# Finer weaving of weight products, an opening in another order, and evictions that stay in PSUM

## What was changed

At the start x is loaded in two pairs with the first two weight pieces between them, the small vectors come from one array packed ahead (later constants likewise), and squares come ahead of the copies of weights, into a scratch buffer. In each norm head one tile of each pair is scaled by ScalarE instead of VectorE, and the transposed halves are finished first half first for both tiles. Relu of the index products, the feed-forward's square, the gates and the output sums work in place in PSUM; the feed-forward's sum goes into x at the last group but one as well. Beside the index products, GLA and both attentions of block one each sweep is cut into two half sweeps of one slice. Shown is the core; the other in-place evictions and the packing of later constants are left out.

```diff
 
+    def halved(fill):
+
+        return [x for step in fill for x in (("front", *step[1:]), step)]
+
     def norm_head(stage, first, then=[]):
 
         two = lambda kind, pair: [(kind, stage, 2 * pair), (kind, stage, 2 * pair + 1)]
@@ -115,11 +119,11 @@
         last = line[-4:]
         if last and all(x[0] == "sweep" for x in last):
             del line[-4:]
-            line.extend(last[0:1] + stats(0) + last[1:3] + two("turn", 0) + last[3:4] + stats(1))
+            line.extend(stats(0) + last[0:3] + two("turn", 0) + last[3:4] + stats(1))
             line.extend(first[0:3] + two("turn", 1) + first[3:4] + then + first[4:])
         else:
-            line.extend(stats(0) + [("columns",)] + two("turn", 0) + stats(1))
-            line.extend(first[0:1] + two("turn", 1) + first[1:4] + [("constants",)] + then + first[4:])
+            line.extend(stats(0) + [("columns",)] + two("stats", 1) + two("turn", 0) + [("scale", stage, 1)])
+            line.extend(first[0:2] + two("turn", 1) + first[2:4] + [("constants",)] + then + first[4:])
 
     if 1 in blocks:
         for l in range(layers):
...
-            weave(idx, U("bk", C_BK, 512, tok()))
+            weave(idx, halved(U("bk", C_BK, 512, tok())))
             line.append(("rstd", l, "bk"))
...
+            weave(gla, halved(U("gz", C_GZ, 512, tok())))
             out = lambda t: [("gla_out", l, t), ("y_tok", l, "a", t)]
...
+            weave(attention("b"), halved(U("cq", C_CQ, 512, tok()) + U("ck", C_CK, 512, tok())))
             line.append(("rstd", l, "cq"))
...
-            weave(attention("c"), branch(1))
+            weave(attention("c"), halved(branch(1)))
...
             sp.dma_start(cf[:], a["cf"]).then_inc(const_loaded, mark(const_loaded, by=16))
-            for t in range(TILES):
-                sp.dma_start(xm[:, t], a["x"][0, t * P:(t + 1) * P, :]).then_inc(x_loaded, mark(x_loaded, by=16))
-            for (name, l), r in COLS.items():
-                src = {"norm_g": "norm_g", "dsa_q": "dsa_qn_g", "dsa_k": "dsa_kn_g", "diff_q": "diff_qn_g",
...
-            note("consts", const_loaded)
-            for t in range(TILES):
-                note(("x", ("n", 0), t), x_loaded)
-            for t in range(TILES):
-                if 1 not in blocks:
-                    note(("x", ("a", 0), t), x_loaded)
+            first_stage = ("n", 0) if 1 in blocks else ("a", 0)
+            for pair, sem in enumerate((first_x_loaded, x_loaded)):
+                for t in (2 * pair, 2 * pair + 1):
+                    sp.dma_start(xm[:, t], a["x"][0, t * P:(t + 1) * P, :]).then_inc(sem, mark(sem, by=16))
+                for t in (2 * pair, 2 * pair + 1):
+                    note(("x", first_stage, t), sem)
+                if pair == 0:
+                    load_weights(0)
+                    load_weights(1)
+            sp.dma_start(rows[0:N_COLS, :], a["rows"]).then_inc(const_loaded, mark(const_loaded, "consts", by=16))
+
...
+            fronts = {step for step in line if step[0] == "front"}
             for step in line:
                 kind = step[0]
-                if kind == "sweep":
-                    sweep(*step[1:])
+                if kind == "front":
+                    sweep(*step[1:], halves=(0,))
+                elif kind == "sweep":
+                    sweep(*step[1:], halves=(1,) if ("front", *step[1:]) in fronts else (0, 1))
...
-                    pe.wait_ge(dve_result, at("xn", stage, t))
+                    pe.wait_ge(act_result if t % 2 == 0 else dve_result, at("xn", stage, t))
...
-            while made[0] < SPLIT and 1 in blocks:
-                high(made[0])
-                made[0] += 1
...
                 elif kind == "stats":
                     _, stage, t = step
+                    opening = made[0] < SPLIT
                     act.wait_ge(*place("x", stage, t))
-                    if t >= 2:
+                    if t >= 2 and not opening:
                         act.wait_ge(product, at("turned", ("turn", stage, t - 2), 1))
-                    act.activation(xn[:, t % 2], xm[:, t], ACT.Square, accum_out=stat[:, 7, t:t + 1])\
+                    if t >= 2 and opening:
+                        act.wait_ge(act_result, at("ss", stage, t - 2))
+                    squared = scr[:, 2 * (t % 2):2 * (t % 2) + 2].rearrange("p a n -> p (a n)") if opening else xn[:, t % 2]
+                    act.activation(squared, xm[:, t], ACT.Square, accum_out=stat[:, 7, t:t + 1])\
                         .then_inc(act_result, mark(act_result, ("ss", stage, t)))
+                    if opening and t % 2 == 1:
+                        for g in range(2):
+                            high(made[0])
+                            made[0] += 1
+                    if opening and t == TILES - 1:
+                        act.wait_ge(act_result, at("ss", stage, t))
+                elif kind == "scale":
+                    _, stage, pair = step
+                    act.wait_ge(dve_result, at("root", step))
+                    act.activation(xn[:, 0], xm[:, 2 * pair], ACT.Copy, scale=nsm[:, 3, 0:1])\
+                        .then_inc(act_result, mark(act_result, ("xn", stage, 2 * pair)))
                 elif kind == "turn":
                     _, stage, t = step
-                    h32 = [ps[:, bank_of.get((step, hb), 0)].rearrange("p (c n) -> p c n", c=4) for hb in range(2)]
-                    for hb in range(2):
-                        act.wait_ge(dve_result, at("h32", step, hb))
-                        act.activation(hTh[:, 4 * hb:4 * hb + 4, t * P:(t + 1) * P], h32[hb], ACT.Copy)\
-                            .then_inc(act_result, mark(act_result, ("hh", step, hb)))
+                    for hb in range(2 * (t % 2)):
+                        for t2 in (t - 1, t):
+                            st = ("turn", stage, t2)
+                            act.wait_ge(dve_result, at("h32", st, hb))
+                            act.activation(hTh[:, 4 * hb:4 * hb + 4, t2 * P:(t2 + 1) * P],
+                                           ps[:, bank_of.get((st, hb), 0)].rearrange("p (c n) -> p c n", c=4), ACT.Copy)\
+                                .then_inc(act_result, mark(act_result, ("hh", st, hb)))
                 elif kind in ("q_turn", "key_turn"):
                     _, l, m, t = step
                     m = m[0]
@@ -1209,8 +1213,8 @@
                 elif kind == "index":
                     _, l, t, h = step
                     act.wait_ge(product, at("dots", step))
-                    act.activation(scratch(("scr", step))[:, 0:WIDTH[t]], ps[:, bank_of.get(step, 0), 0:WIDTH[t]], ACT.Relu)\
-                        .then_inc(act_result, mark(act_result, ("relu", step), ("free", step)))
+                    b = ps[:, bank_of.get(step, 0), 0:WIDTH[t]]
+                    act.activation(b, b, ACT.Relu).then_inc(act_result, mark(act_result, ("relu", step)))
...
+                    dve.tensor_tensor(b, b, grow[:, c * 512:(c + 1) * 512], ALU.mult).then_inc(dve_result, mark(dve_result))
+                    dve.wait_ge(dve_result, now(dve_result))
+                    dve.tensor_tensor(dst, b, dst, ALU.add)\
+                        .then_inc(dve_result, mark(dve_result, free, *([("x", ("f", l), idx)] if c else [])))
...
-                    dve.tensor_tensor(tmp, b, tmp, ALU.mult).then_inc(dve_result, mark(dve_result, ("relu2", i, s), free))
+                    dve.tensor_tensor(b, b, tmp, ALU.mult).then_inc(dve_result, mark(dve_result, ("relu2", i, s), ("free", key)))
...
+                    dve.tensor_tensor(F[g % 2][1][:, idx, t0:t0 + n], b, F[g % 2][0][:, idx, t0:t0 + n].bitcast(F32), ALU.subtract)\
+                        .then_inc(dve_result, mark(dve_result, free, *([] if mode == "feat0" else [("f", l, g, idx)])))
...
+                    if g == FF_GROUPS - 2:
+                        dve.tensor_tensor(b, b, acc, ALU.add).then_inc(dve_result, mark(dve_result))
+                        dve.wait_ge(dve_result, now(dve_result))
+                    dve.tensor_tensor(b, b, grow2[:, c * 512:(c + 1) * 512], ALU.mult).then_inc(dve_result, mark(dve_result))
                     dve.wait_ge(dve_result, now(dve_result))
                     stage = ("a", l + 1) if l + 1 < layers else "end"
-                    dve.tensor_tensor(dst, dst, tmp, ALU.add)\
-                        .then_inc(dve_result, mark(dve_result, ("free", key), *([("x", stage, idx)] if c else [])))
+                    fin = c and g == FF_GROUPS - 1
+                    dve.tensor_tensor(dst, b, dst, ALU.add)\
+                        .then_inc(dve_result, mark(dve_result, free, *([("x", stage, idx)] if fin else [])))
...
-                    for k in range(2):
-                        t = 2 * pair + k
-                        dve.wait_ge(dve_result, at("guess", step, 3, k))
-                        dve.tensor_scalar(xn[:, t % 2], xm[:, t], y[:, k:k + 1], -1.0 / 8192.0, ALU.mult, ALU.mult)\
```

(135 more changed lines are left out.)

17 lines of the change are left out of this document (removed).

## The computation

```python
def first_block(x, ...):
    for l in range(DEPTH):                       # DEPTH = 2
        h = _rms(x, norm_g[l])
        proj = h @ w_in[l]                       # 1024 x 9304
        (gq, gk, gv, ga, gz, bq, bk, bv, iq, ik, iw, bz,
         cq, ck, cv, cz, gate) = jnp.split(proj, SPLIT_AT, axis=-1)
        y_a = _gla(gq, gk, gv, ga, ...) * jax.nn.silu(gz)            # gated linear attention
        y_b = _dsa(bq, bk, bv, iq, ik, iw, ...) * jax.nn.silu(bz)    # index scores, top 128 keys, softmax
        y_c = _diff(cq, ck, cv, ...) * jax.nn.silu(cz)               # difference of two softmaxes
        g = jax.nn.sigmoid(gate.reshape(B, T, N_BRANCH, D_MODEL))
        merged = (g[:, :, 0] * (y_a @ w_br[l, 0]) + g[:, :, 1] * (y_b @ w_br[l, 1])
                  + g[:, :, 2] * (y_c @ w_br[l, 2]))
        x = x + merged @ w_out[l]
    return x
```

## Baseline

| what | before |
|---|---|
| median of 3 runs | 2839.28 us (2834.9 to 2841.01) |
| profiled execution, its own time | 2836.87 us |
| span of the profile | 2834.8 us |
| busy TensorE matmul | 2523.5 us, 89% |
| busy VectorE | 1439.2 us, 51% |
| busy ScalarE | 943.5 us, 33% |
| busy GpSimd | 878.7 us, 31% |
| DMA | 256.01 MB, mean 90 GB/s |

### One profiled run, no edit

How to read it: one execution, slowest core, us unless ns; L and a number is a source line. 1 busy time by engine, 2 the same in 40 slices (tenths; PEclk the granted TensorE clock), 3 DMA queues, 4 the chain that set the end, 5 groups by cost and what they waited for, 6 DMA issues and landing times. The chain is left out here.

```text
span 2834.8 us, 34357 instructions
## 1 busy us (share of the span) xinstructions
PE 2523.5 (89%) x12303; PEld 2008.5 (71%) x12303; DVE 1439.2 (51%) x2993; ACT 943.5 (33%) x1695; POOL 878.7 (31%) x366
## 2 busy tenths in 40 slices
PE   5998999889999899989977878999997777899999
PEld 4676877677768677767776547878776644787877
DVE  4496243654368733365465456454556554623334
ACT  3433243432343224342233442322223354232221
POOL 2332314233324242323422002454442200244442
PEclk9999999999999999999998799999998889999999
DMA  4232414134323241313432002444433200233332
GB/s 140 88 90 67 148 39 134 45 97 164 126 65 90 90 141 54 110 58 106 162 88 64 1 1 60 141 162 142 147 121 83 64 1 1 60 95 99 95 96 77
DMA packets 133573, 256.01 MB, mean 90 GB/s; under 512 B 23382, under 2 KB 30116, under 8 KB 133412
## 3 DMA queue, kind: packets, MB, share of 16 engines
q1 hardware_dynamic: 133412, 253.83, 28.5%
HBM read 249.60 MB, written 4.19 MB: 90 GB/s over the span
## 5 line engine op out<-in xcount | busy, mean ns | idle before, releaser
L693 POOL TENSOR_TENSOR wl<-raw,wh 128x1024 fp32r<-128x1024 f32 (+2 forms) x362 | 878.5, 2431 | 1928.5 <-ACT wh L1070 1927.3
L763 PE MATMUL ps<-wh,hTh 128*128 128x512 f32 (+3 forms) x1600 | 645.6, 403 | 16.1 <-DVE hTl L1626 16.1
L1070 ACT ACTIVATE wh<-raw 128x1024 fp32r<-128x1024 f32 (+2 forms) x362 | 379.9, 1049 | 841.4 <-PE ps L763 440.9
L763 PE MATMUL ps<-wl,hTh 128*128 128x512 f32 (+3 forms) x1600 | 625.7, 391 | 0.0
L763 PE MATMUL ps<-wh,hTl 128*128 128x512 f32 (+3 forms) x1600 | 625.2, 391 | 0.0
L763 PEld LDWEIGHTS ps<-wh,hTh 128*128 128x128 f32 x1600 | 311.9, 195 | 86.2 <-issue 30.8
L763 PEld LDWEIGHTS ps<-wh,hTl 128*128 128x128 f32 x1600 | 310.6, 194 | 60.3
L763 PEld LDWEIGHTS ps<-wl,hTh 128*128 128x128 f32 x1600 | 312.1, 195 | 52.7
L763 PE MATMUL ps<-hTh,wh 128*128 128x512 f32 (+2 forms) x704 | 258.8, 368 | 4.9 <-DVE hTl L1626 3.7
L763 PE MATMUL ps<-hTh,wl 128*128 128x512 f32 (+2 forms) x704 | 257.8, 366 | 0.0
L763 PE MATMUL ps<-hTl,wh 128*128 128x512 f32 (+2 forms) x704 | 257.7, 366 | 0.0
(11 more groups left out here) (262 smaller groups left out, 3277.1 us busy)
## 6 DMA issues: line engine op xcount, KB each, us to landing
raw<-in_w_in_dram SPq DMA_DIRECT2D x160, 512.0 KB, 3.6
raw<-in_w_ff_dram SPq DMA_DIRECT2D x128, 512.0 KB, 3.7
modw<-in_w_mod_dram SPq DMA_DIRECT2D x96, 512.0 KB, 4.7
raw<-in_w_br_dram SPq DMA_DIRECT2D x24, 512.0 KB, 3.7
raw<-in_w_out_dram SPq DMA_DIRECT2D x24, 512.0 KB, 3.7
xm<-in_x_dram SPq DMA_DIRECT2D x8, 512.0 KB, 4.5
raw<-in_w_out_dram SPq DMA_DIRECT2D x16, 256.0 KB, 3.9
raw<-in_w_in_dram SPq DMA_DIRECT2D x8, 408.0 KB, 3.3
```

Source lines behind the costliest of these rows:

```text
L693: pool.tensor_tensor(piece(wl, g % RING, u), piece(raw, g % RING, u), piece(wh, g % SPLIT, u).bitcast(F32), ALU.subtract)\
L763: last = pe.matmul(*args, start=(q == 0 and c == 0 and n_pass == 0), stop=(q == u["quarters"] - 1 and c == u["chunks"] - 1 and n_pass == 2))
L1070: act.activation(piece(wh, g % SPLIT, u), piece(raw, g % RING, u), ACT.Copy)\
```

## Expected

The prediction took TensorE to bound the kernel almost everywhere, busy 89% of the span. Its terms, 13 + 10 + 6 + 1 - 2 = 28 us, took 2839 to 2811 us, range 2795 to 2827.

## On the chip

The kernel now needs 2.3% less time.

The kernel after takes 2771.03 us (median, 2768.94 to 2775.02) against 2837.77 us: a ratio of 0.9766, 95% interval 0.9749 to 0.9783. That is 66.7 us less, where 28 less were forecast, and it lies outside the forecast range.

The account below looks back on a forecast made before the run.

Parts of the forecast that it names:

- opening: Start of the kernel: squares at 7 to 9 us, first weight product at about 23 us instead of 36.13; 13 us off.
- heads: Five later norm heads: scaling one tile per pair on ScalarE and finishing first halves first saves perhaps 2 us each, 10 us.
- half sweeps in attention: Attention's waits for probabilities, 19.9 us: half sweeps spread the same products more finely; 6 us counted.
- the end: End of the kernel: one VectorE pass fewer, 1 us saved.
- PSUM banks held longer: Holding PSUM banks longer gives back 2 us of the saving.
- The change can only win where TensorE waits: Whole kernel: TensorE is busy 89% of the span; gains only at the start, five later norm heads, beside index, GLA, attention.
- the chain from squares to the first product: Start of the kernel: squares at 7 to 9 us put the first weight product at about 23 us.
- the order of TensorE's own steps there hardly moves: Later norm heads: most of TensorE's waits, 23.1 us for scaled x and 19.8 for h's low half, opening included, stay.
- strongest way to a slower kernel: Index products: relu in place holds three banks; 0.8 us for each of 64 products adds 51 us, 2862 us; slower 0.04.

## Review

### Why the forecast had the direction right and less than half of the size

The change saved 66.7 us (2837.77 to 2771.03); the forecast's sum was 28 us: opening 13, heads 10, half sweeps in attention 6, the end 1, less 2 for PSUM banks held longer. The step that failed is "The change can only win where TensorE waits: at the start, at the five later norm heads, and beside index, GLA and attention". It leaves the feed-forward out, although TensorE waited there for PSUM banks, and that part alone is about half of the gap. Three other terms were too small: with only the later claim undone the kernel still took 2791.4 us, below the forecast range.

- **Banks: -2 forecast, +19 measured in the feed-forward.** The forecast saw that banks are freed later and missed that the diff's loop also claims them later: each slice's bank when that slice begins, not both at the head of a sweep. In the feed-forward TensorE had stood still 17.9 us in 16 places until VectorE had squared the second slice. The kernel before with only this claim moved took 2821.01 instead of 2837.56 us, 16.6 us less; the kernel after with only this claim undone took 2791.4 instead of 2771.03, 20.4 us more. By the traces this is the largest single part of the gain (19 us, the opening 18), and it comes from three lines that had to move so that half sweeps could exist. The wait was on the list of TensorE's waits; only the rows for the heads and attention were used.
- **Opening: 13 forecast, 18 measured.** Right in mechanism by the traces, though no run undoes the opening by itself: squares were put at 7 to 9 us and came at 7.70. The mis-sized term is the chain from squares to the first product, taken over at 15.0 us (21.12 to 36.13); it became 11.2 (7.70 to 18.90). VectorE's first two tiny operations, on 128x2 elements, took 1.75 and 2.26 us while GpSimd subtracted weight pieces without a break from 15.87 to 27.42 us, and 0.17 each after, with GpSimd idle until 10.91: 3.7 of the 3.8 us. That GpSimd is the cause is read from these traces; no run isolates it. The Trainium skill, "SBUF — State Buffer", section "SBUF: two separate sides", says that VectorE, in a mode that uses two ports (or with two inputs from SBUF, against a GpSimd operation that reads SBUF), shares one pair of ports with GpSimd as an exclusive lock, and that whichever starts first keeps it for its whole instruction. The trace agrees in the waiting: the first of these operations starts at 23.40 us, when a subtraction has been running since 22.78, and both end only when a subtraction does (25.15 and 27.44 us, subtractions 25.12 and 27.42). That these operations run in such a mode is not shown here.
- **Five later heads: 10 forecast, 17 measured, and for the wrong reason.** The forecast gave the gain to scaling one tile on ScalarE and to finishing both tiles' first halves first. With the scaling undone the kernel took 2772.69 us and with the order by halves undone 2767.24, against 2771.03: taking out either one loses nothing (both at once were not taken out), and the order by halves only moves TensorE's wait from the low part of h to the scaled x. The step that failed here is "the order of TensorE's own steps there hardly moves, so most of these waits stay": the two waits together (the opening's included) fell from 42.9 to 26.2 us. It is ScalarE's order that moved: squares no longer stand behind a weight copy that itself waits for TensorE, and at the last head they start 1.46 instead of 5.11 us after the sum into x begins. With only this order undone the kernel took 2783.58 us, 12.6 us more, and the two waits were 35.2 us. Of the heads' 17 us 8.6 are placed by that run; the rest was not isolated, and 5.1 us of it lie at the first head of block two's second layer, where the feed-forward's last sum is also shorter.
- **Half sweeps: 6 forecast, 16 measured by leaving them out.** The kernel after with whole sweeps everywhere took 2786.73 us, 15.7 us more. Attention b saves 9.7 us, of which nothing is left there with whole sweeps; attention c, with over a sweep to each step already, saves 5.5 and loses only some 2 of them so. The larger part was not in the sum at all: beside the index products half sweeps pay for relu in place.
- **The way to slower was real, and cured.** The forecast's strongest way to a slower kernel was that relu in place holds the three index banks until VectorE has read them. With whole sweeps TensorE does wait for those banks, 16.2 us in all (10.8 and 5.4), and the stretch around layer 0's index products takes 60.2 us against 50.8 before. With half sweeps it is 50.3, and 2.4 us of the wait are left. The forecast priced 0.8 us for each of 64 products; whole sweeps cost a quarter of a microsecond each, 16.2 over 64. Its reason, VectorE busy 65.92 of 70 us there, was read from the wrong stretch: those 70 us (140 to 210) are the choice of the top keys, and beside the index products VectorE was busy 25.21 of 40.4 us.
- **The end: 1 forecast, 1.2 saved** between the last weight matmul and the end of the span, by the two traces.

### What to carry to other kernels

Read TensorE's whole list of waits against the diff, also for stretches that the change does not name: here TensorE's program asked for two buffers at once when it needed the second one six matmuls later, and removing sixteen short waits made the largest single part of the gain. Ahead of a chain that TensorE waits for, look at what stands in each engine's queue before the chain's first step; a copy that waits for the very engine that will wait costs more than its own microsecond (here it held the squares up by 3.65 us at the last head). Undoing one part of a change at a time shows what that part is worth in the company of the others: half sweeps were worth 15.7 us, much of it because relu in place, another part of the same change, had taken the slack away.

### What the runs showed of the hardware

VectorE's scaling of a 128x1024 tile takes 0.74 to 0.75 us alone and up to 2.84 beside a GpSimd subtraction. With both tiles of each pair scaled on VectorE again the collision was back and cost nothing measurable (2772.69 against 2771.03 us).

Not every VectorE operation is held up so. In the kernel before, the first one after the squares, on 128x2 elements, took 0.17 us alone; in five places a subtraction was already running, and there it took 0.32 to 1.75 and ended within 0.03 us of the subtraction's end. An operation of the root on 128x1 elements never took more than 0.27, though 13 of its 72 times lay wholly beside a subtraction (durations min/median/max in ns):

```profile
L1583 DVE TENSOR_SCALAR nsm<-stat x12: 169/170/1752, 23.4 to 2462.1; 128x2 f32<-128x2 f32 x12
...
L1592 DVE TENSOR_SCALAR nsm<-nsm x72: 260/266/274, 27.5 to 2463.9; 128x1 f32<-128x1 f32 x72
```

Block two's mixers and attention, whose steps the change leaves almost as they were, are unsteady from trace to trace: against the kernel before the same stretch of a layer came out between 4.0 us shorter and 9.1 us longer in the seven other traces, so a single profile does not place a few microseconds across it. The granted TensorE clock, the mean of stretches at its two levels 1.2 and 2.4 GHz, is low there. In layer 1, from the query product to the output product (most of that stretch), the kernel before takes 212 us at 0.88, and the slowest of the others, the one with the squares put back behind the copy, 220 us at 0.84, with the same work (stretch, then busy us by engine, clock, DMA).

```profile
2191.00:2403.00 212.00, 165.64 (x979) 112.44 (x977) 107.87 (x307) 95.12 (x236) 22.45 (x9) 0.88 0.08 24
```

```profile
2145.00:2365.00 220.00, 174.79 (x978) 116.66 (x976) 107.44 (x307) 95.09 (x236) 22.46 (x9) 0.84 0.08 23
```
